# Up and output projections in halves and quarters of the columns, without high and low parts, and a larger ring of weight tiles, in a transformer layer on eight cores

## The edit

The out and up projections use whole float32 tiles; only the tiles up to V are split (SPLIT, 28 tiles to 20). In both, the 64 own tokens are multiplied with two halves of the columns, which go to partitions 0 to 63 and 64 to 127; the halo tokens, in a block of 32, with four quarters of 32 partitions each (in the up projection these are the two halves of two successive k, added later by `conv_halo`). The up projection runs five chunks of four blocks and one of two. x, the result and the final gain lie in halves over 128 partitions, and the halo rows of x come as a tensor of their own.

`LATE` grows from 8 to 18 tiles, over `wh` and `wl` too. At the start ScalarE squares x, with the high parts of tiles 1 and 2 in between, VectorE adds the squares in three steps, and six small matmuls give the sums by token instead of a matmul by ones and a diagonal. Attention's result is copied by ScalarE and VectorE, without parts.

```diff
-SPLIT = [n for n in range(N_UP) if not N_W1 <= n < N_V]
+SPLIT = [n for n in range(N_OUT) if not N_W1 <= n < N_V]
...
-CHUNK = 2
-CHUNKS = FT // CHUNK
-CW = 2 * CHUNK * P
-CT = 4
+CHUNK = 4
+CHUNK_BLOCKS = [CHUNK] * (FT // CHUNK) + [FT % CHUNK]
+CHUNKS = len(CHUNK_BLOCKS)
+SIDES = 2
+DH, DQ = D // 2, D // 4
+HTOK = 32
...
-LATE = 2 * KT * T * 4 // (D * 4)
+LATE = (2 * KT * T + 2 * SPLIT_RING * D) // D
...
+def up_tile(c, k):
+    w = CHUNK_BLOCKS[c] * P * SIDES
+    return N_UP + sum(CHUNK_BLOCKS[:c]) * SIDES + k * w // D, k * w % D
...
+        late = place[0]
         wh, wl = sb("wh", [P, SPLIT_RING, D], F32R), sb("wl", [P, SPLIT_RING, D], F32R)
-        late = place[0]
         hT_h, hT_l = sb("hT_h", [P, KT, T], F32R), sb("hT_l", [P, KT, T], F32R)
...
                 if n == N_V:
                     sp.dma_start(x1[:, :], xq_d).then_inc(own_in, 16)
+                    sp.dma_start(x1h[:, :], xh_d).then_inc(own_in, 16)
...
-                g_.tensor_tensor(sq[:, min(k, 1), :], xT[:, k, :], xT[:, k, :], ALU.mult).then_inc(sq_done, 1)
-                if k:
-                    pool.wait_ge(sq_done, k + 1)
-                    g_.tensor_tensor(sq[:, 0, :], sq[:, 0, :], sq[:, 1, :], ALU.add).then_inc(sq_added, 1)
-            root(0, slice(0, P), slice(0, TB + 1))
...
                 a.activation(hT_h[:, k, :], xT[:, k, :], ACT.Identity, scale=vec[:, V_AGAIN + k:V_AGAIN + k + 1]).then_inc(hT_h_done, 1)
+                if k == 5:
+                    high(1)
...
-            highs(1, 3)
+            for k in range(KT):
+                a.activation(sq[:, k, :], xT[:, k, :], ACT.Square).then_inc(sq_done, 1)
+                if k == 3:
+                    high(2)
...
-            highs(i_v + 3, i_out + 1)
+            high(i_v + 3)
...
-            highs(i_out + 1, i_out + 3)
...
+                o_copy(2 * h, copy, oT_even)
...
+                a.activation(u_tok[:, c % 2, 0:w], bank[c % 2][:, 0:w], ACT.Identity, scale=u_factor[:, 0:1]).then_inc(u_copied, 1)
+                a.activation(uh_tok[:, c % 2, 0:w], bank[2 + c % 2][:, 0:w], ACT.Identity, scale=u_factor[:, 1:2]).then_inc(uh_copied, 1)
...
+            for step, n in enumerate((4, 2, 1)):
+                if step == 0:
+                    dve.wait_ge(sq_done, KT)
+                else:
+                    dve.wait_ge(sq_added, step)
+                v_.tensor_tensor(sq[:, 0:n, :], sq[:, 0:n, :], sq[:, n:2 * n, :], ALU.add).then_inc(sq_added, 1)
...
+            v_.tensor_scalar(meansq[:, 0:TB], sc[0][:, 0:TB], 1.0 / D, EPS, ALU.mult, ALU.add).then_inc(mean_done, 1)
+            v_.tensor_scalar(meansq[0:Q, TB:TB + 1], sc[0][0:Q, TB:TB + 1], 1.0 / D, EPS, ALU.mult, ALU.add).then_inc(mean_done, 1)
...
-            v_.tensor_tensor(blocks_, sc[0][:, :].rearrange("p (t c) -> p t c", c=P), each, ALU.mult).then_inc(diag_step, 1)
-            own, halo = (slice(0, OWN), slice(T - OWN, T)), (slice(OWN, Q), slice(Q0, T - OWN))
-            for r, cs in (own, halo):
-                v_.tensor_tensor(diag[r, 1, r], sc[0][r, cs], ident[r, r], ALU.mult).then_inc(diag_step, 1)
-            dve.wait_ge(diag_step, 3)
-            v_.tensor_reduce(sumsq[:, 0:TB], blocks_, AX, ALU.add).then_inc(sumsq_done, 1)
-            for r, cs in (own, halo):
-                v_.tensor_reduce(sumsq[r, TB:TB + 1], diag[r, 1, r], AX, ALU.add).then_inc(sumsq_done, 1)
...
-            lows(i_v + 3, i_out, i_out + 1, i_out + 2)
-            window_units = range(UNITS, 2 * UNITS + 3)
-            for first, end in ((0, WITH_V3), (WITH_V3, len(window_units))):
-                for n in window_units[first:end]:
-                    if n % 2:
-                        pt_unit(dve, v_.tensor_copy, n, pt_dve)
-                lows(i_out + 3 if first == 0 else i_out + 4)
...
-            lows(*range(i_out + 5, len(SPLIT)))
...
+            lows(i_v + 3)
+            for n in range(UNITS, 2 * UNITS + 3):
+                if n % 2:
+                    pt_unit(dve, v_.tensor_copy, n, pt_dve)
+            for h in range(PAIRS):
+                dve.wait_ge(o_ready, h + 1)
+                o_copy(2 * h + 1, v_.tensor_copy, oT_odd)
...
+            wait_used(dve, N_UP - 1)
+            v_.tensor_tensor(x1[:, :], sc[0][:, :], x1[:, :], ALU.add).then_inc(x1_done, 1)
+            v_.tensor_tensor(x1h[:, :], sc[1][:, 0:DQ], x1h[:, :], ALU.add).then_inc(x1_done, 1)
+            dve.wait_ge(hT2_ready, 1)
+            mgain = vec[:, V_MGAIN:V_MGAIN + KT]
+            v_.tensor_tensor(hT2[:, :, :].rearrange("p (h k) t -> p h k t", h=2), tr[0][:, :].rearrange("p (k h t) -> p h k t", h=2, t=OWN),
+                             mgain.rearrange("p (h k) -> p h k", h=2).unsqueeze(3).broadcast_to([P, 2, KT // 2, OWN]), ALU.mult).then_inc(hT2_done, 1)
...
+            def conv_halo(c):
+                n = CHUNK_BLOCKS[c]
+                dve.wait_ge(uT_ready, c + 1)
+                src = tr[1][:, 0:n * P].rearrange("p (b e s t) -> p e s b t", b=n, e=2, s=SIDES)
+                if c:
+                    dve.wait_ge(conv_done, convs(c - 1))
+                v_.tensor_copy(uT[:, c % 2, :, 0:n, 0:HALO], src[:, 0, :, :, 0:HALO]).then_inc(uhT_done, 1)
+                dve.wait_ge(uhT_done, 2 * c + 1)
+                v_.tensor_tensor(uT[:, c % 2, :, 0:n, 0:HALO], src[:, 1, :, :, 0:HALO], uT[:, c % 2, :, 0:n, 0:HALO], ALU.add).then_inc(uhT_done, 1)
...
-                    pe.wait_ge(sq_added, KT - 1)
-                    t_.matmul(sc[0][:, :], ones[:, :], sq[:, 0, :], start=True, stop=True).then_inc(ms_ready, 1)
+                    pe.wait_ge(sq_added, 3)
+                    for t in range(TB):
+                        t_.matmul(sc[0][:, t:t + 1], sq[:, 0, t * P:(t + 1) * P], ones[:, 0:1], start=True, stop=True)
...
+            for j in range(KT):
+                n = N_OUT + j
+                wait_tile(pe, n)
+                if j % R == 0:
+                    pe.wait_ge(oT_even, 2 * (j // R + 1))
+                    pe.wait_ge(oT_odd, 2 * (j // R + 1))
+                w = slots[slot_of(n)[0]]
+                for h in range(2):
+                    t_.matmul(sc[0][OWN * h:OWN * h + OWN, :], oT[:, j, HALO:Q], w[:, DH * h:DH * h + DH], start=(j == 0), stop=(j == KT - 1))
+                for q in range(4):
+                    m = t_.matmul(sc[1][HTOK * q:HTOK * q + HTOK, 0:DQ], oT[:, j, 0:HTOK], w[:, DQ * q:DQ * q + DQ], start=(j == 0), stop=(j == KT - 1))
+                m.then_inc(whole, 1)
+            pe.wait_ge(x1_done, 1)
+            for k in range(4):
...
-                for m_ in range(2 * CHUNK):
-                    m = t_.transpose(bank[2 + c % 2][:, m_ * Q:(m_ + 1) * Q], u_tok[:, c % 2, m_ * P:(m_ + 1) * P], ident[0:Q, 0:Q])
+                pe.wait_ge(uh_copied, c + 1)
+                if c == 0:
+                    pe.wait_ge(hT2_done, 2)
+                else:
+                    pe.wait_ge(uT_done, c)
+                    pe.wait_ge(uhT_done, 2 * c)
+                for b in range(CHUNK_BLOCKS[c]):
+                    t_.transpose(tr[0][:, b * P:(b + 1) * P], u_tok[:, c % 2, b * P:(b + 1) * P], ident[:, :])
+                    m = t_.transpose(tr[1][:, b * P:(b + 1) * P], uh_tok[:, c % 2, b * P:(b + 1) * P], ident[:, :])
                 m.then_inc(uT_ready, 1)
...
                     wait_tile(pe, n)
-                    for kk in range(2):
-                        k = 2 * q + kk
-                        if c == 0:
-                            pe.wait_ge(hT2_high, k + 1)
-                        m = t_.matmul(dst, hT2[:, k, :], slots[slot_of(n)[0]][:, CW * kk:CW * kk + CW], start=(k == 0), stop=(k == KT - 1))
...
+                    for z in range(SIDES):
+                        t_.matmul(bank[c % 2][OWN * z:OWN * z + OWN, 0:w], hT2[:, k, :], side(k, z), start=(k == 0), stop=(k == KT - 1))
+                    if k % 2:
+                        if c == 0 and k == 1:
+                            pe.wait_ge(hT2_done, 2)
+                        for kk in (k - 1, k):
+                            for z in range(SIDES):
+                                r = HTOK * (SIDES * (kk % 2) + z)
+                                m = t_.matmul(bank[2 + c % 2][r:r + HTOK, 0:w], hT2h[:, kk, :], side(kk, z), start=(kk < 2), stop=(kk >= KT - 2))
+                            if up_tile(c, kk)[0] != up_tile(c, k)[0] or kk == k:
...
+                    if k == 3 and c:
                         channels(c - 1)
```

More of the change, by code:

```diff
@@ L474, in _ @@
             scale(0)
-            for i in range(split_index(N_V), split_index(N_OUT)):
+            for i in range(split_index(N_V), len(SPLIT)):
                 low(i)
@@ L675, in lows @@
                         make_low(dve, v_, i)
-            i_q, i_ks, i_kw, i_v, i_out = (split_index(n) for n in (N_Q, N_KS, N_KW, N_V, N_OUT))
+            i_q, i_ks, i_kw, i_v = (split_index(n) for n in (N_Q, N_KS, N_KW, N_V))
+            dve.wait_ge(const_ready, 3)
+            for z, w in ((halves, OWN), (quarters, HTOK)):
+                for r in range(0, P, w):
```

(28 more changed lines are left out.)

263 lines of the change are left out of this document (121 added, 142 removed).

## The program it belongs to

```python
h = rmsnorm(x, attn_norm)
q, kc, vc, ks, vs, kw, vw, gate_logit = split(h @ w_in)      # 16 heads of 64, 4 key groups
k_cmp, v_cmp = compress(kc), compress(vc)                     # 32 tokens -> one, two-layer gelu
o = gate0 * softmax(q k_cmp) v_cmp + gate1 * softmax(q ks) vs + gate2 * softmax(q kw) vw
x = x + o @ w_out                                             # 1024 -> 1024
u = rmsnorm(x, mlp_norm) @ w_up                               # 1024 -> 2 * 2816
a, g = split(causal_conv_3_taps(u))
x = x + (silu(g) * a) @ w_down                                # 2816 -> 1024
out = rmsnorm(x, final_norm)
```

## The kernel as it stood

| | us |
|---|---|
| median of 3 runs (lowest 285.02, highest 306.09) | 287.33 |
| the profiled execution | 287.06 |
| span of its slowest core, core 5 (the others from 278.4) | 285.3 |
| TensorE busy on it | 255.6 |
| VectorE busy | 126.9 |
| GpSimd busy | 104.8 |
| ScalarE busy | 88.8 |

### Its profile

One profiled execution on the slowest core, in us unless ns is written; L12 is line 12 of the kernel. 1 busy time (PEld: TensorE's weight loads), 2 busy tenths in 40 slices (PEclk: granted clock), 3 DMA queues, 4 the chain that ended last, 5 costly groups with the idle time before them and its releaser, 6 DMA issues.

```text
span 285.3 us, 3079 instructions; the slowest of 8 cores (278.4 to 285.3 us)
## 1 busy us (share of the span) xinstructions
PE 255.6 (90%) x1101; PEld 141.5 (50%) x1101; DVE 126.9 (44%) x255; ACT 88.8 (31%) x176; POOL 104.8 (37%) x144
## 2 busy tenths in 40 slices
PE   0367998999999997999889999999999999999990
PEld 0235874688643996348668555333333333333320
DVE  0699949931532356647623134003333333335003
ACT  3573115493134132852206332411111111112002
POOL 2699833939823720445900300112222222222001
PEclk9997999999999999999979999999999999999997
DMA  6999934874000289120200499999999999989801
GB/s 159 313 341 346 303 106 123 276 261 117 1 0 0 88 289 292 70 74 0 76 0 0 158 294 319 327 382 319 316 302 297 293 287 322 319 284 297 310 2 37
DMA packets 16316, 57.77 MB, mean 203 GB/s; under 512 B 1835, under 2 KB 2347, under 8 KB 16301
## 3 DMA queue, kind: packets, MB, share of 16 engines
q1 hardware_dynamic: 15581, 56.38, 61.7%
q10 hardware_dynamic: 720, 1.20, 1.5%
HBM read 57.30 MB, written 0.26 MB: 202 GB/s over the span
## 4 chain that ended last, share of the span: by engine, by line
PE 82%; DVE 11%; DMA 3%; ACT 1%; POOL 1%; issue 1%; DVEq 0%; POOLq 0%; SPq 0%; ACTq 0%
PE bank L1135 26%; PE bank L1065 7%; PE bank L1146 7%; PE bank L973 6%; PE bank L1000 5%; PE bank L904 5%; DVE hT_l L682 4%; PE bank L905 4%; PE bank L906 4%; DMA xT_s<-xT 3%; PE bank L913 3%; PE bank L1086 3%; PE bank L915 3%; PE bank L914 3%; DVE wl L300 2%; PE bank L1016 2%
## 5 line engine op out<-in xcount | busy, mean ns | idle before, releaser
L1135 PE MATMUL bank<-slot,hT 128*66 128x512 f32 x176 | 77.4, 592 | 0.0
L1135 PEld LDWEIGHTS bank<-slot,hT 128*66 128x66 f32 x176 | 23.5, 138 | 44.9 <-issue 44.6
L904 PE MATMUL bank<-hT_h,wh 128*128 128x512 f32 x64 | 28.8, 450 | 15.4 <-DVE hT_l L682 14.1
L857 DVE SCALAR_TENSOR_TENSOR conv<-uT,vec,conv 128x64 f32<-128x64 f32 x88 | 21.1, 282 | 45.6 <-POOL conv L450 41.1
L300 DVE TENSOR_TENSOR wl<-slot,wh 128x1024 fp32r<-128x1024 f32 x21 | 34.9, 1679 | 14.1 <-ACT wh L508 14.0
L508 ACT ACTIVATE wh<-slot 128x1024 fp32r<-128x1024 f32 x28 | 29.3, 1056 | 36.4 <-PE bank L906 14.9
L450 POOL TENSOR_SCALAR conv<-uT,vec 128x64 f32<-128x64 f32 x44 | 18.2, 429 | 60.3 <-ACT uT L515 60.3
L300 POOL TENSOR_TENSOR wl<-slot,wh 128x1024 fp32r<-128x1024 f32 x7 | 17.7, 2533 | 25.1 <-ACT wh L508 25.1
L904 PEld LDWEIGHTS bank<-hT_h,wh 128*128 128x128 f32 x64 | 12.6, 197 | 27.5 <-issue 17.7
L905 PE MATMUL bank<-hT_h,wl 128*128 128x512 f32 x64 | 26.2, 410 | 0.0
L906 PE MATMUL bank<-hT_l,wh 128*128 128x512 f32 x64 | 26.1, 407 | 0.0
(11 more groups left out here) (152 smaller groups left out, 337.1 us busy)
## 6 DMA issues: line engine op xcount, KB each, us to landing
slot<-weights SPq DMA_DIRECT2D x102, 512.0 KB, 6.2
xT_s<-xT SPq DMA_DIRECT2D x4, 512.0 KB, 10.1
tab<-positions ACTq DMA_DIRECT2D x1, 673.5 KB, 9.0
x<-x_own SPq DMA_DIRECT2D x1, 264.0 KB
fgain<-final_gain SPq DMA_DIRECT2D x1, 256.0 KB, 7.7
out<-result SPq DMA_DIRECT2D x2, 128.0 KB, 2.3
wg<-w_gate ACTq DMA_DIRECT2D x1, 192.0 KB, 9.4
w2k<-w_k ACTq DMA_DIRECT2D x1, 128.0 KB, 10.7
```

The lines of the kernel that those rows point to most:

```text
L857: v_.scalar_tensor_tensor(conv[:, c % 2, m, :], uT[:, c % 2, m, tap:tap + OWN], gain(V_TAP + tap * 2 * FT + channel(c, m)), conv[:, c % 2, ...
L904: t_.matmul(dst[:, :], wh[:, s, c], hT_h[:, k, :], start=(k == 0), stop=False)
L1135: m = t_.matmul(dst, hT2[:, k, :], slots[slot_of(n)[0]][:, CW * kk:CW * kk + CW], start=(k == 0), stop=(k == KT - 1))
```

## Measured

Run time went down by 5.4%.

The changed kernel takes 271.0 us (270.6 to 271.6), the kernel before 287.2 beside it: a ratio of 0.946, with a 95% interval from 0.940 to 0.952. The slowest core of the profiled execution (270.68 us) is core 5 again; its span fell from 285.3 to 268.8.

The account below looks back on a forecast made before the run. It took TensorE's matmul stream to bound the kernel (82% of the 285.3 us span). Terms -4.5 - 4.2 + 2.4 + 0.8 - 6.9 = -12.4 gave span 272.9, with 1.8 over it 274.7 us; range 266 to 283.

Parts of the forecast that it names:

- Start: Up to the first Q matmul: squares and sums leave GpSimd, so VectorE's low parts run faster; -4.5 us.
- Rival D: The start gives nothing, with ScalarE's squares and tile 1 standing ahead of high parts; 279.2 us, chance 0.13.
- V projection: V stage: with out tiles unsplit, VectorE's copies no longer stand behind a low part; -4.2 us.
- Out projection: Out projection stage: float32 halves and quarters with sixteen changes of shape, 13.7 us against 11.3; +2.4 us.
- Into the up projection: Between out and up projection: add, four transposes and gain in line, 2.0 us against 1.2; +0.8 us.
- Up projection: Up stage: halves, quartets, transposes and 54 changes of shape sum to 71.1 us against 78.0; -6.9 us.
- price per change: Out and up projections: TensorE loses 0.17 us at each change of array shape, range 0.14 to 0.20.
- rival B: Out and up projections: halves and quarters need no drain between them, 11.9 us goes, weights bind; 268 us, chance 0.2.
- Rival C: Out and up projections: only two quarters run at a time, so quartets cost double; 298 us, chance 0.07.
- The covers: Up stage: copies, convolution and activation stay hidden behind TensorE; a failed cover of the copies would cost 4 us.
- Ring, down projection, tail: Weight ring grown from 17 to 27 tiles, unchanged down loop, and the end after it: 0 us.
- Rival E: Behind V: the weight stream binds at 290 GB/s; 279.5 us, chance 0.08.

Follow-up runs that it names:

- The edit to the kernel before: Kernel before with only the low part of the third out tile moved behind the first copies in VectorE's queue; 288.0 against 290.8 us, one execution each.
- the two regroupings: Changed kernel with the up projection's quarters run every four k-steps, or once per chunk with the transposes behind them; 268.1 and 267.4 us.

## Review

### Why the prediction was right, and where its sizes were off

**Start (-4.5 said, -4.8 measured).** The mechanism holds: GpSimd beside VectorE costs some 3.0 us. The Trainium skill (SBUF — State Buffer, "SBUF: two separate sides") says that VectorE and GpSimd share one pair of ports as an exclusive lock, which a VectorE instruction with two inputs in SBUF needs against a GpSimd instruction that reads SBUF. The hT_l rows, 0.75 us alone and up to 1.53 beside GpSimd, agree. What the working had wrong is what ends the start. It let the norm end it, with TensorE done at 38.3 and the row matmul at 39.8, so the diagonal at 38.7; the diagonal was done at 38.99, but TensorE only at 40.20, and the row matmul stood behind that. The second projection began when it was said to (20.79, said 20.7); its first matmuls ran at the lower level of the clock, 1.2 GHz:

```profile
20.79:23.72 2.93, 2.93 (x7) 2.37 (x8) 1.23 (x1) 2.93 (x6) 0.00 (x0) 0.50 1.01 319
```

Six matmuls pass in these 2.93 us (a seventh begins) instead of 6 x 0.23 = 1.4, which is 1.5 of the 1.9. Of the eight cores only 2 and 5 lost clock here, and their first Q matmul starts 1.1 us or more behind that of the others (40.3 and 40.5 against 38.0 to 39.1): this is what makes them the slowest two. TensorE had idled for 2.54 us before hT_l, up to 19.00, but cores 1 and 7 idled for 2.9 and 2.8 there and kept the full clock, so why these two fell is open. The working added up to -6.0, and 1.5 was held back for pauses and for the lower clock, without a sum; that the size then fits is in part luck. Rival D named the place that holds the start now (tile 1 ahead of the last high parts): it costs 2.2 us, not the whole gain.

**V projection (-4.2, -4.2).** Right in place and size, and in the blocked queue as the cause; why that low part took 4.10 us the prediction did not ask, and it was GpSimd beside it. The edit to the kernel before takes away the wait alone and makes all cores equal.

**Out projection (+2.4, +1.5).** Two terms were mis-sized: a quartet of 256 columns takes 0.43 us, not the 0.52 by the pace of the instructions, and a change 0.147, not 0.17: 8 x 0.09 + 16 x 0.023 = 1.1 of too much.

**Into the up projection (+0.8, +1.0).** As said; nothing hides the add, the transposes (0.67, said 0.44) and the gain.

**Up projection (-6.9, -8.8).** The step that failed in size is the price per change: 54 x (0.17 - 0.144) = 1.4, and four quartets of 256 columns too dear by 0.09 each, 0.4. The places in the earlier trace rows gave 0.14 to 0.20; the nearest to halves and quarters, the 0.14 behind the transposes of the down projection, was the right one. Halves to quarters does pay: rival B's "no drain" falls with the two regroupings, whose 24 and 36 changes give back 0.144 and 0.140 each. The Trainium skill (TensorEngine Tiling (Array Packing), Key Properties) has the change of mode drain the engine, and the price at every change agrees. Whether the time goes into a drain or into loading the new weights these runs do not separate: in the trace the weight loads of a quartet begin at 184.57, together with its first matmul. Rival C (two quarters at a time, quartets near 1.7) falls with the 0.85 per quartet of 512 columns. The covers held: TensorE is busy for 69.25 of 69.25 us.

**Ring, down projection, tail (0, -1.2).** The ring is indeed worth nothing. The weights arrive first, but with 5 us to spare; B's floor behind V, 107 + 2 + 0.9 = 110 us by the sum, is 108.9 measured in the median, 110.9 on the slowest core. Rival E (290 GB/s) falls with 335 GB/s. The tail was put at 0 without a sum; -1.5 was measured. Its timelines on the three engines:

```profile
262.72 0.69 DVE L908 TENSOR_TENSOR x<-bank,x 128x512 f32<-128x512 f32 x1 [12.25 <-PE bank L1200]
```

```profile
263.45 0.63 ACT L676 ACTIVATE sq<-x 128x512 f32<-128x512 f32 x1 [13.63 <-DVE x L908]
```

```profile
265.58 0.75 DVE L914 SCALAR_TENSOR_TENSOR result<-x,rstd_tok,fgain 128x512 f32<-128x512 f32 x1 [0.78 <-POOL rstd_tok L432]
```

One add, one square, one result on 128 rows. Before, the timelines have two of each on 64 rows, of 512 columns too, and the second ones stood in line:

```profile
278.42 0.63 ACT L663 ACTIVATE sq<-x 64x512 f32<-64x512 f32 x1 [15.24 <-DVE x L877]
...
279.15 0.63 ACT L663 ACTIVATE sq<-x 64x512 f32<-64x512 f32 x1
```

An instruction's time goes by its columns, not by its rows (0.63 us with 64 rows and with 128), so the second square went away (0.73 from one start to the other), and the second result with its store: from the first result to the end of the span it is 4.1 us before and 3.2 after.

The sum, -12.4, lacked 4.1 us: 1.9 in the up projection, 0.9 in the out projection, 1.5 in the tail, 0.3 in the start, less 0.5 in small losses. Two things were wrong beyond a size: what ends the start, and the tail, whose halves were taken to cost nothing.

### What to carry to other kernels

Packing four narrow products side by side pays for itself only if the array seldom changes shape: price each change (0.14 to 0.15 us here) and group the products of one shape, as long as the weights in their slots allow it. Halving the rows of a short instruction does not halve its time, so put the two halves on the two halves of the partitions. And before taking more off the busy engine, measure the floor of the next one: here leaving out 18 us of matmuls bought 3.5, because the weights stood 5 us behind.

### What was not expected of the hardware

The quartets of 256 columns are not held up by their eight records: 0.43 us, where 16 small records had come 0.07 apart. VectorE's copy of 512 columns with one input slows down beside GpSimd even more than hT_l does, 0.42 to 1.51 us, and one of 16 columns from 0.17 to 1.01. Where VectorE and GpSimd start within a few ns of each other, the later one can wait for more than one instruction: VectorE's low part in the V stage took 4.10 us instead of 1.23. And all eight cores load 334 to 337 GB/s each for 69 us, against 314 in the same stage before, on core 5.
